# Recurrent prompt of the first mixer: a new order of one turn on TensorE, POOL and VectorE

## Chip, cores, metric

The kernel runs on one core of a Trainium2 chip, as one launch. The metric is the device time of an execution in microseconds (us), lower is better.

## What is computed

The reference is one inference step of a hybrid decoder trunk with two layers, for a prompt of 1024 tokens and for 8 samples of 8 tokens. Layer 0 mixes with forgetting attention and with an RWKV-7 recurrence, layer 1 with a gated delta rule; a gated feed-forward block with a short convolution follows each. The change lies in the RWKV-7 part of layer 0, for the prompt. There, per head of 64 columns (8 heads), the reference runs over the tokens:

```python
def step(S, inp):
    rt, wt, kt, vt, at, bt = inp
    sa = jnp.einsum('bhij,bhj->bhi', S, at)
    S = S * wt[:, :, None, :] + sa[..., None] * bt[:, :, None, :] + vt[..., None] * kt[:, :, None, :]
    return S, jnp.einsum('bhij,bhj->bhi', S, rt)
```

The decay `wt`, the gate and the vectors `at`, `bt` come from the shifted projection, with three low-rank products: `tanh(wd) @ w2`, `ad @ a2` and `sigmoid(gd) @ g2`. Each head's output is then normalised (mean and variance over its 64 columns), scaled, and gated.

## The kernel before

`rwkv_prompt` (from L2604) does not step through tokens. It takes the 1024 tokens as 8 blocks of 128, and within a block solves a unit triangular system of 128 rows per head. The inverse of that system is built in levels: 16x16 diagonal blocks by forward substitution on VectorE (`substitute`, L3258 on), then three levels that join blocks of 16, 32 and 64. Level q has two rounds of matmuls on TensorE, `product(t, q)` (L2842, L2844) and `join(t, q)` (L2861, L2863, L2866); ScalarE copies the product out of PSUM (L3033, L3035), and VectorE adds the joined part (`add_join`, L3278, L3280). For levels 0 and 1 POOL multiplies the matrix by a mask first (`level`, L3145).

Four blocks are under way at a time. The loop over `slots` runs once per turn on each engine, and in turn t an engine works on block t+2 (the elementwise part: shift, low-rank products, decays, keys, Gram matrix), on block t+1 (substitution), on block t (levels, second Gram matrices), on block t−1 (solve, outputs, state) and on block t−2 (the normalised output). `has(i)` leaves out what does not exist, so the full turns are those with all of it, and the last two turns have no block t+2.

The order inside a turn is written out by hand, one list per engine, and each engine takes its list in order. Semaphores tie the lists together. The steps that matter here:

- TensorE: `first_rhs` (L2875, L2880) makes the right-hand side of the system for block t−1 in PSUM bank 6; `solve` (L2898) multiplies by the inverse, into bank 7; `turn_y` (L2915) transposes the output of block t−2 into the same bank 7, so `solve` waits for ScalarE's copy of it (`store_y`, L3070). `turn_low` (L2759) transposes the low-rank inputs of block t+2, `lowrank` multiplies them: L2766 and L2768 for decay and `a`, L2771 for the gate. L2771 writes the bank that L2766 wrote, so it waits for VectorE's first `add_rank` (L3219). `cumulate` (L2777, L2780) sums the log decays and needs `logw_done` of VectorE. `outputs` (L2875 to L2908) forms the outputs and the next state. `grams2` (L2802) makes three more matrices, which VectorE masks; `turn_tilded` (L2794) transposes four tiles and `gram` (L2802) closes the turn.
- ScalarE: copies out of PSUM in the order of its list; at the end of a turn it copies the Gram matrix (L3026) and applies `tanh` to the next low-rank inputs (L2966, L2967).
- VectorE: `gate_low` (L3195) waits for that `tanh`; `scale_y` (L3325 to L3329), `add_rkv` (L3205 to L3209), substitution in three pieces, `sum_k` (L3213), `add_rank` (L3219), `decays` (L3225, L3228), `keys` (L3231 to L3240; L3240 reads what `cumulate` made), `centre`, `next_state` (L3306 to L3316), `mask2` (L3290, three masks LBr, LKa, LKr), `add_low` (L3191), `tilde` (L3245 to L3252), `sum_bonus` (L3256), `variance` (L3320).
- POOL: `root_y` (L3161), `level` (L3145), `root_k` (L3130), `bonus` (L3137, L3138), `scales` (L3153 to L3157).
- The queue of SP: as soon as the Gram matrix is copied it writes its diagonal blocks to memory (L2702, 8 transfers), reads them back in another layout (L2707) for the substitution, loads the rows of a later block, and writes the substituted blocks back (L2715 to L2724).

`turn_tilded` uses PSUM banks 4 and 5, into which the second of `grams2` wrote, and so waits for `mask2(t, 1)`:

```python
if n < 2:
    pe.wait_ge(s["gp_done"], i + 1)
    pe.wait_ge(s["expd"], 4 * i + 3)
    if i >= 2:
        pe.wait_ge(s["masked2"], 3 * (i - 2) + 2)
```

## Time and profile before

| | us |
|---|---|
| median of 3 runs | 4246.38 (4244.02 to 4256.14) |
| profiled execution | 4247.27 |
| its span | 4245.6 |
| TensorE busy in the span | 3726.1 |
| VectorE busy | 2307.8 |
| ScalarE busy | 1033.4 |
| POOL busy | 1298.7 |
| the stage of `rwkv_prompt`, 436.18 to 878.80 | 442.62 |
| TensorE busy in the stage | 344.97 |
| VectorE busy in the stage | 308.36 |

The profile is one execution. A busy time is the sum of an engine's instructions; DMA issues and waits do not count. The stage is found by the first and last instruction of its lines, and its engines' shares are read from it and not from the whole span, since the other stages have other limits. The clock of TensorE is shown as the share of full speed that was granted. A row's duration holds what an engine waits inside an instruction, and the bracket at a row's end is the idle time ahead of it with what ended it.

### The profile page before, as it was taken

The page shows a single profiled execution, that of the slowest core. Times are in us where ns is not written, and L with a number is a line of the kernel's source. Part 1 is how long each engine was busy: PE and PEld are TensorE (multiplying, and loading weights), DVE is VectorE, ACT ScalarE, POOL GpSimd, SP SyncE. Part 2 cuts the span into 40 slices and gives each one's busy share as a digit, 9 for nine tenths or more (in the row PEclk, how much of TensorE's full clock was granted, in tenths as well). Part 3 has the DMA queues.
Part 4 walks back from the last instruction along what each step waited for, and adds up shares of the span by engine and source line. Part 5 has one row for each costly group of instructions (what it writes and reads, how often), then busy time and mean ns, then how long its engine had stood idle before and what let it go on. Part 6 is the DMA issues. An engine that isn't in the chain of part 4 may idle for free. (4 is left out here: it accounts for less than half of the span.)

```text
span 4245.6 us, 64509 instructions
## 1 busy us (share of the span) xinstructions
PE 3726.1 (88%) x23773; PEld 3539.6 (83%) x23773; DVE 2307.8 (54%) x4107; ACT 1033.4 (24%) x1911; POOL 1298.7 (31%) x1034
## 2 busy tenths in 40 slices
PE   8998588865777989999998899858886999999997
PEld 8998377853656889999998899747876999999996
DVE  3155678634552256556565766137764266565654
ACT  2000233225774121111111222013541111111113
POOL 4221233223213332323332232224433333232321
PEclk9999699866888989999999999877886999999998
DMA  5254211022107411111110222223223211111101
GB/s 181 78 156 147 95 45 44 7 63 74 24 3 266 140 44 55 35 54 35 54 35 27 65 87 77 85 68 75 69 66 81 44 50 50 40 49 40 47 32 51
DMA packets 372301, 290.81 MB, mean 68 GB/s; under 512 B 100815, under 2 KB 338703, under 8 KB 371781
## 3 DMA queue, kind: packets, MB, share of 16 engines
q1 hardware_dynamic: 322072, 214.51, 17.6%
q10 hardware_dynamic: 44940, 57.32, 3.9%
q0 software_dynamic: 5120, 16.78, 1.1%
q8 instruction: 99, 1.62, 0.2%
q14 instruction: 70, 0.57, 0.0%
HBM read 216.46 MB, written 74.06 MB: 68 GB/s over the span
## 5 line engine op out<-in xcount | busy, mean ns | idle before, releaser
L1037 PE MATMUL fup_acc<-ffn_high,w_wh 128*128 128x364 f32 (+1 forms) x2112 | 700.8, 332 | 19.7 <-DVE ffn_low L1157 15.0
L1038 PE MATMUL fup_acc<-ffn_low,w_wh 128*128 128x364 f32 (+1 forms) x2112 | 699.0, 331 | 0.0
L1039 PE MATMUL fup_acc<-ffn_high,w_wl 128*128 128x364 f32 (+1 forms) x2112 | 698.6, 331 | 0.0
L1213 DVE TENSOR_TENSOR trunk_xT<-fup_dn,trunk_xT 128x364 f32<-128x364 f32 x528 | 282.6, 535 | 256.5 <-PE fup_dn L1069 256.5
L1037 PEld LDWEIGHTS fup_acc<-ffn_high,w_wh 128*128 128x128 f32 x2112 | 401.2, 190 | 23.3 <-issue 9.3
L1038 PEld LDWEIGHTS fup_acc<-ffn_low,w_wh 128*128 128x128 f32 x2112 | 401.3, 190 | 0.0
L1039 PEld LDWEIGHTS fup_acc<-ffn_high,w_wl 128*128 128x128 f32 x2112 | 401.1, 190 | 0.0
L1067 PE MATMUL fup_dn<-fup_gh,fup_dh 128*128 128x364 f32 (+1 forms) x1056 | 346.8, 328 | 0.0
L1068 PE MATMUL fup_dn<-fup_gl,fup_dh 128*128 128x364 f32 (+1 forms) x1056 | 346.2, 328 | 0.0
L1069 PE MATMUL fup_dn<-fup_gh,fup_dl 128*128 128x364 f32 (+1 forms) x1056 | 345.8, 327 | 0.0
L354 PE MATMUL p_acc<-p_wh,even_in_high 128*128 128x296 f32 (+1 forms) x936 | 281.9, 301 | 9.0 <-DVE even_in_low L393 6.4
L355 PE MATMUL p_acc<-p_wl,even_in_high 128*128 128x296 f32 (+1 forms) x936 | 282.2, 302 | 0.0
L356 PE MATMUL p_acc<-p_wh,even_in_low 128*128 128x296 f32 (+1 forms) x936 | 281.1, 300 | 0.0
L954 POOL TENSOR_TENSOR w_wl<-w_ws,w_wh 128x1024 fp32r<-128x1024 f32 x108 | 259.4, 2402 | 8.7
L1121 ACT ACTIVATE fup_conv<-fup_hp,fup_cur 128x1024 f32<-128x1024 f32 x88 | 109.6, 1245 | 577.1 <-DVE fup_hs L1188 577.1
L971 POOL COPY fup_cur<-ffn_taps 128x4 f32 (+1 forms) x88 | 16.4, 186 | 709.6 <-DVE fup_conv L1202 709.6
L1201 DVE SCALAR_TENSOR_TENSOR fup_conv<-fup_hp,fup_cur,fup_conv 128x1024 f32<-128x1024 f32 x176 | 225.4, 1280 | 3.1
L952 POOL CAST w_wh<-w_ws 128x1024 fp32r<-128x1024 f32 x108 | 126.8, 1174 | 318.1 <-PE fup_acc L1039 258.2
L1185 DVE TENSOR_TENSOR fup_hp<-fup_acc,fup_rs 128x364 f32<-128x364 f32 (+1 forms) x264 | 125.4, 506 | 158.1 <-PE fup_acc L1039 146.7
L1068 PEld LDWEIGHTS fup_dn<-fup_gl,fup_dh 128*128 128x128 f32 x1056 | 198.6, 188 | 0.0
L1067 PEld LDWEIGHTS fup_dn<-fup_gh,fup_dh 128*128 128x128 f32 x1056 | 198.2, 188 | 0.1
L1069 PEld LDWEIGHTS fup_dn<-fup_gh,fup_dl 128*128 128x128 f32 x1056 | 198.1, 188 | 0.0
(778 smaller groups left out, 8678.4 us busy)
## 6 DMA issues: line engine op xcount, KB each, us to landing
w_ws<-in_ffn_w_up SPq DMA_DIRECT2D x88, 512.0 KB, 4.0
fup_ds<-in_ffn_w_down SPq DMA_DIRECT2D x22, 1024.0 KB, 5.9
fs_kp<-in_cache_fox_k SPq DMA_DIRECT2D x64, 256.0 KB, 5.1
fs_vp<-in_cache_fox_v POOLq DMA_DIRECT2D x64, 256.0 KB, 5.2
ev<-p_o ACTq DMA_DIRECT2D x104, 148.0 KB, 1.8
p_ws<-in_ev_w_in SPq DMA_DIRECT2D x12, 1184.0 KB, 6.8
qkv<-gqkv_conv ACTq DMA_DIRECT2D x24, 544.0 KB, 2.7
w_ws<-in_od_w_in SPq DMA_DIRECT2D x24, 512.0 KB, 4.1
```

The source lines that it names most:

```text
L354: pe.matmul(ps, xh[:, k, cols], wh[:, b, k], start=(k == 0), stop=False)
L355: pe.matmul(ps, xh[:, k, cols], wl[:, b, k], start=False, stop=False)
L356: mm = pe.matmul(ps, xl[:, k, cols], wh[:, b, k], start=False, stop=(k == KD - 1))
L954: pool.tensor_tensor(wl[:, b], ws[:, b], wh[:, b], ALU.subtract).then_inc(low, 1)
L1037: pe.matmul(ps, wh[:, b, k], xh[:, k, c0:c0 + w_], start=(k == 0), stop=False)
L1038: pe.matmul(ps, wh[:, b, k], xl[:, k, c0:c0 + w_], start=False, stop=False)
L1039: mm = pe.matmul(ps, wl[:, b, k], xh[:, k, c0:c0 + w_], start=False, stop=(k == KD - 1))
L1067: pe.matmul(ps, dh[:, s, cols], gh[:, s, c0:c0 + w_], start=(s == 0), stop=False)
L1068: pe.matmul(ps, dh[:, s, cols], gl[:, s, c0:c0 + w_], start=False, stop=False)
L1069: mm = pe.matmul(ps, dl[:, s, cols], gh[:, s, c0:c0 + w_], start=False, stop=(s == 1))
L1201: dve.scalar_tensor_tensor(cp, hp[:, b, j:j + SEQ], cur[:, b, j:j + 1], cp, ALU.mult, ALU.add)
L1213: dve.tensor_tensor(xT[:, t, c0:c0 + w_], dn[m % 2][:, :w_], xT[:, t, c0:c0 + w_], ALU.add).then_inc(added, 1)
```

## The change

Four lists get another order; no operation is added, removed or altered.

- TensorE: `first_rhs` goes ahead of `product(t, 0)`; `turn_low` behind `turn_y`; `solve` ahead of `lowrank`.
- ScalarE: `copy_u0` goes ahead of `copy_product(t, 0)`, as TensorE's list wants it.
- POOL: the mask multiply of level 1 is made for block t at the front of its own turn, and not for block t+1 one turn ahead.
- VectorE: `add_join(t, 0)` goes ahead of `sum_k`; `mask2(t, 0)` ahead of `next_state`; `variance`, `add_join(t, 2)` and `add_low` go behind the masks, in this order, and `sum_bonus` behind them.

```diff
--- before.py
+++ after.py
@@ -2917,20 +2917,19 @@
 
             for t in slots:
                 new, now, old, gone = has(t + 2), has(t), has(t - 1), has(t - 2)
+                if old:
+                    first_rhs(t - 1)
                 if now:
                     product(t, 0)
-                if old:
-                    first_rhs(t - 1)
-                if new:
-                    turn_low(t + 2)
-                if now:
                     join(t, 0)
                 if gone:
                     turn_y(t - 2)
                 if new:
-                    lowrank(t + 2)
+                    turn_low(t + 2)
                 if old:
                     solve(t - 1)
+                if new:
+                    lowrank(t + 2)
                 if now:
                     product(t, 1)
                 if new:
@@ -3072,10 +3071,10 @@
             tanh_low(0)
             for t in slots:
                 new, now, old, gone = has(t + 2), has(t), has(t - 1), has(t - 2)
+                if old:
+                    copy_u0(t - 1)
                 if now:
                     copy_product(t, 0)
-                if old:
-                    copy_u0(t - 1)
                 if new:
                     copy_low(t + 2)
                 if gone:
@@ -3165,16 +3164,15 @@
             for q in range(2):
                 pool.tensor_tensor(last[q], last[q], par["mu"][:NB, last_cols[q]], ALU.mult).then_inc(s["last_mixed"], 1)
             for t in slots:
-                new, nxt, old = has(t + 2), has(t + 1), has(t - 1)
+                new, nxt, now, old = has(t + 2), has(t + 1), has(t), has(t - 1)
                 if has(t - 2):
                     root_y(t - 2)
+                if now:
+                    level(t, 1)
                 if nxt:
                     level(t + 1, 0)
                 if new:
                     root_k(t + 2)
-                if nxt:
-                    level(t + 1, 1)
-                if new:
                     bonus(t + 2)
                 if old:
                     scales(t - 1)
@@ -3340,11 +3338,10 @@
                     add_rkv(t + 2)
                 if nxt:
                     substitute(t + 1, 1, 7)
-                if new:
-                    sum_k(t + 2)
                 if now:
                     add_join(t, 0)
                 if new:
+                    sum_k(t + 2)
                     add_rank(t + 2)
                 if nxt:
                     substitute(t + 1, 7, 10)
@@ -3357,21 +3354,23 @@
                     add_join(t, 1)
                 if old:
                     centre(t - 1)
-                    next_state(t - 1)
                 if now:
                     mask2(t, 0)
+                if old:
+                    next_state(t - 1)
+                if new:
+                    tilde(t + 2)
+                if now:
+                    mask2(t, 1)
+                    mask2(t, 2)
+                if old:
+                    variance(t - 1)
+                if now:
+                    add_join(t, 2)
                 if has(t + 3):
                     add_low(t + 3)
                 if new:
-                    tilde(t + 2)
-                if now:
-                    add_join(t, 2)
-                    mask2(t, 1)
-                    mask2(t, 2)
-                if new:
                     sum_bonus(t + 2)
-                if old:
-                    variance(t - 1)
                 if has(t + 3):
                     gate_low(t + 3)
 
```

On TensorE, in the middle of a full turn, the order before is this (`rw_low` are the low-rank inputs, `rwt_wa` and `rwt_g` the low-rank weights, `rw_u` the solution, `rw_NL` the masked matrix of `product`):

```order
L2915 MATMUL rw_PS<-trunk_ident,rw_y 128x128 x4
L2766 MATMUL rw_PS<-rwt_wa,rw_lowT 128x512
L2768 MATMUL rw_PS<-rwt_wa,rw_lowT 128x512
L2771 MATMUL rw_PS<-rwt_g,rw_lowT 128x512
L2898 MATMUL rw_PS<-rw_u,trunk_xT 128x64 x8
L2842 MATMUL rw_PS<-trunk_xT,rw_NL 128x128 x8
L2777 MATMUL rw_PS<-rw_gp,rw_cen 128x512
```

And now:

```order
L2915 MATMUL rw_PS<-trunk_ident,rw_y 128x128 x4
L2759 MATMUL rw_PS<-trunk_ident,rw_low 128x128 x2
L2898 MATMUL rw_PS<-rw_u,trunk_xT 128x64 x8
L2766 MATMUL rw_PS<-rwt_wa,rw_lowT 128x512
L2768 MATMUL rw_PS<-rwt_wa,rw_lowT 128x512
L2771 MATMUL rw_PS<-rwt_g,rw_lowT 128x512
L2842 MATMUL rw_PS<-trunk_xT,rw_NL 128x128 x8
L2777 MATMUL rw_PS<-rw_gp,rw_cen 128x512
```

`turn_low` and the solve now stand ahead of the three low-rank products, and `product(t, 1)` right behind them.

On VectorE, at the end of a full turn, before (`rw_S` is the state, `rw_LBr`, `rw_LKa` and `rw_LKr` the masked matrices, `rw_low` the next low-rank inputs, `trunk_xT` the inverse):

```order
L3316 TENSOR_TENSOR rw_S<-rw_S,rw_ecs 128x512
L3290 COPY_PREDICATED rw_LBr<-trunk_tri,rw_PS 128x2x4x128
L3191 TENSOR_TENSOR rw_low<-rw_prv,rw_raw 128x256
L3245 TENSOR_TENSOR rw_e<-rw_cur,rw_e 128x512
L3249 TENSOR_TENSOR rw_bt<-rw_za,rw_e 128x512
L3250 TENSOR_TENSOR rw_kt<-rw_kf,rw_e 128x512
L3252 SCALAR_TENSOR_TENSOR rw_e<-rw_kk,rw_e 128x512
L3280 COPY trunk_xT<-rw_PS 64x4x64 x2
L3290 COPY_PREDICATED rw_LKa<-rw_strict,rw_PS 128x2x4x128
L3290 COPY_PREDICATED rw_LKr<-trunk_tri,rw_PS 128x2x4x128
L3256 TENSOR_REDUCE rw_bon<-rw_rk 128x8
L3320 TENSOR_REDUCE rw_s<-trunk_xT 128x8
```

And now (the lines behind the edits have moved up by one or two):

```order
L3288 COPY_PREDICATED rw_LBr<-trunk_tri,rw_PS 128x2x4x128
L3304 TENSOR_TENSOR rw_ecs<-rw_ecm 128x4
L3311 TENSOR_TENSOR rw_S<-rw_PS,rw_S 64x4x64 x2
L3314 TENSOR_TENSOR rw_S<-rw_S,rw_ecs 128x512
L3243 TENSOR_TENSOR rw_e<-rw_cur,rw_e 128x512
L3247 TENSOR_TENSOR rw_bt<-rw_za,rw_e 128x512
L3248 TENSOR_TENSOR rw_kt<-rw_kf,rw_e 128x512
L3250 SCALAR_TENSOR_TENSOR rw_e<-rw_kk,rw_e 128x512
L3288 COPY_PREDICATED rw_LKa<-rw_strict,rw_PS 128x2x4x128
L3288 COPY_PREDICATED rw_LKr<-trunk_tri,rw_PS 128x2x4x128
L3318 TENSOR_REDUCE rw_s<-trunk_xT 128x8
L3319 TENSOR_SCALAR rw_yv<-rw_s 128x8
```

The mask into `rw_LBr` is now ahead of the state, and `add_low` and the two copies into `trunk_xT` no longer stand between it and the other two masks.

On POOL, from `root_y` to `bonus`, before (`rw_NL` is what `level` makes):

```order
L3161 TENSOR_TENSOR rw_yr<-rw_yv,trunk_half 128x8
L3145 TENSOR_TENSOR rw_NL<-trunk_xT,rw_upper 128x512 x2
L3130 TENSOR_TENSOR rw_r<-rw_m,trunk_half 128x8
L3145 TENSOR_TENSOR rw_NL<-trunk_xT,rw_upper 128x512 x2
L3137 TENSOR_TENSOR rw_rk<-rw_cur,rw_kf 128x512
L3138 TENSOR_TENSOR rw_rk<-rw_rk,rwt_r_k 128x512
```

And now:

```order
L3160 TENSOR_TENSOR rw_yr<-rw_yv,trunk_half 128x8
L3144 TENSOR_TENSOR rw_NL<-trunk_xT,rw_upper 128x512 x4
L3129 TENSOR_TENSOR rw_r<-rw_m,trunk_half 128x8
L3136 TENSOR_TENSOR rw_rk<-rw_cur,rw_kf 128x512
L3137 TENSOR_TENSOR rw_rk<-rw_rk,rwt_r_k 128x512
```

All four multiplies of a turn now stand ahead of `root_k`, and `bonus` follows `root_k` directly.

## Rows read from the trace of the kernel before

**Rows 1.** Windows, two turns: start:end, length, busy per engine, granted clock, DMA share, GB/s
```profile
586.46:631.23 44.77, 37.22 (x327) 33.56 (x327) 39.85 (x73) 15.08 (x29) 17.06 (x13) 0.96 0.18 51
...
631.23:679.34 48.11, 40.12 (x326) 36.53 (x327) 38.05 (x73) 15.12 (x29) 15.96 (x13) 0.89 0.17 47
```

**Rows 2.** Waits inside the stage: who waited for whom, us in total, times, longest
```profile
DVE rw_gp L3240 <- PE rw_PS L2780: 19.4, 5, 5.4
...
PE rw_PS L2802 <- DVE rw_LBr L3290: 5.7, 7, 0.8
```

**Rows 3.** Timeline, VectorE, end of the short turn: start, us, engine, line, operation [idle, releaser]
```profile
623.22 0.42 DVE L3191 TENSOR_TENSOR rw_low<-rw_prv,rw_raw 128x256 f32<-128x256 f32 x1
...
625.96 0.74 DVE L3280 COPY trunk_xT<-rw_PS 64x256 f32<-64x256 f32 x2
...
626.62 1.27 DVE L3290 COPY_PREDICATED rw_LKa<-rw_strict,rw_PS 128x1024 f32<-128x1024 int32 x1
...
633.89 1.08 DVE L3195 TENSOR_SCALAR rw_low<-rw_low 128x128 f32<-128x128 f32 x1 [3.43 <-ACT rw_low L2967]
```

**Rows 4.** Timeline, VectorE, middle of the short turn
```profile
600.16 1.28 DVE L3219 TENSOR_TENSOR rw_za<-rw_PS,rwt_wa 128x512 f32<-128x512 f32 x2
...
605.09 1.65 DVE L3236 SCALAR_TENSOR_TENSOR rw_kf<-rw_kf,rw_cur 128x512 f32<-128x512 f32 x1
...
606.66 1.75 DVE L3237 TENSOR_TENSOR rw_za<-rw_kk,rw_za 128x512 f32<-128x512 f32 x1
```

**Rows 5.** Timeline, VectorE, the same place one turn later
```profile
650.52 0.69 DVE L3236 SCALAR_TENSOR_TENSOR rw_kf<-rw_kf,rw_cur 128x512 f32<-128x512 f32 x1
...
656.41 0.69 DVE L3240 TENSOR_TENSOR rw_gp<-rw_PS,rw_gp 128x512 f32<-128x512 f32 x1 [4.60 <-PE rw_PS L2780]
```

**Rows 6.** Timeline, POOL, middle of the short turn
```profile
604.84 3.02 POOL L3145 TENSOR_TENSOR rw_NL<-trunk_xT,rw_upper 128x512 f32<-128x512 f32 x2 [4.08 <-PE rw_PS L2842]
```

**Rows 7.** Timeline, VectorE, lead-in of the stage
```profile
449.42 0.68 DVE L3237 TENSOR_TENSOR rw_za<-rw_kk,rw_za 128x512 f32<-128x512 f32 x1
```

**Rows 8.** Timeline, POOL, lead-in of the stage
```profile
449.58 1.65 POOL L3137 TENSOR_TENSOR rw_rk<-rw_cur,rw_kf 128x512 f32<-128x512 f32 x1 [3.25 <-DVE rw_kf L3236]
```

**Rows 9.** Timeline, TensorE, first half of the short turn
```profile
596.25 1.02 PE L2766 MATMUL rw_PS<-rwt_wa,rw_lowT 128*128 128x512 f32 x2
...
600.89 1.12 PE L2771 MATMUL rw_PS<-rwt_g,rw_lowT 128*128 128x512 f32 x2 [2.76 <-DVE rw_za L3219]
...
601.86 1.90 PE L2898 MATMUL rw_PS<-rw_u,trunk_xT 128*128 128x64 f32 x16
```

**Rows 10.** Timeline, TensorE, first half of the next turn
```profile
646.32 1.22 PE L2771 MATMUL rw_PS<-rwt_g,rw_lowT 128*128 128x512 f32 x2 [3.41 <-DVE rw_za L3219]
...
647.34 3.51 PE L2898 MATMUL rw_PS<-rw_u,trunk_xT 128*128 128x64 f32 x16
...
650.64 3.63 PE L2842 MATMUL rw_PS<-trunk_xT,rw_NL 128*128 128x128 f32 x16
```

**Rows 11.** Timeline, TensorE, end of the short turn
```profile
628.04 1.06 PE L2794 MATMUL rw_PS<-trunk_ident,rw_e 128*128 128x128 f32 x8 [1.02 <-DVE rw_LKa L3290]
```

**Rows 12.** Timeline, TensorE, end of the last full turn and the turn behind it
```profile
770.32 1.94 PE L2794 MATMUL rw_PS<-trunk_ident,rw_e 128*128 128x128 f32 x8 [1.11 <-DVE rw_LKa L3290]
...
785.11 1.97 PE L2898 MATMUL rw_PS<-rw_u,trunk_xT 128*128 128x64 f32 x16 [0.77 <-ACT even_mix_rwT L3070]
...
788.16 2.02 PE L2842 MATMUL rw_PS<-trunk_xT,rw_NL 128*128 128x128 f32 x16 [1.08 <-issue]
```

**Rows 13.** Timeline, ScalarE, first half of the short turn
```profile
592.74 0.38 ACT L2973 COPY rw_lowT<-rw_PS 128x256 f32<-128x256 f32 x1
```

**Rows 14.** Windows, TensorE alone: start:end, length, busy, granted clock, DMA share, GB/s
```profile
647.34:654.11 6.77, 6.77 (x34) 0.51 0.00 0
...
785.11:791.11 6.00, 4.92 (x43) 1.00 0.00 1
...
803.00:814.00 11.00, 8.35 (x63) 0.56 0.13 13
```

## Prediction

> **What bounds the kernel now.** I went to the stage that the change edits, the first mixer's recurrent prompt, and cut it into turns. A turn here runs from the start of one `gram` on TensorE to the start of the next, and every turn issues the same work. The windows show what the reader has to see first: the same work takes 44.77 us in one turn and 48.11 us in the next [rows 1]. In the short turn VectorE is busy for 39.85 us of 44.77, so VectorE's chain sets the length, not TensorE. In the long turn TensorE has grown by 2.9 us of busy time for the same matmuls, at a granted clock of 0.89 in place of 0.96.
>
> The waits and the timeline say where. In both turns TensorE stands idle in front of the third low-rank product L2771, because the adds `add_rank` on VectorE come late: 2.76 us in the short turn [rows 9], 3.41 us in the long one [rows 10]. Behind the 2.76 us the solve L2898 takes 1.90 us; behind the 3.41 us it takes 3.51 us, and the granted clock over it and the product behind it is 0.51, the lower of the two levels, 1.2 GHz [rows 9, 10, 14]. `cumulate`, which stands behind both, is late by that much, and VectorE waits 4.60 us for it at L3240 [rows 5]. This wait comes 19.4 us in all in 5 places [rows 2]. Four of them are full turns like this one; the fifth is a short one in the lead-in.
>
> The end of a turn is a second chain. TensorE's `turn_tilded` waits for VectorE's `mask2(t, 1)`, which writes LKa, to free the PSUM banks [rows 11]; `gram`, ScalarE's copies and `tanh_low` follow, and VectorE then stands 3.43 us idle in front of `gate_low` [rows 3]. So what VectorE does ahead of LKa lengthens the turn, and what it does behind LKa fills that hole.
>
> **The change part by part.**
>
> *Solve ahead of the low-rank products.* The solve leaves the stretch between `add_rank` and `cumulate`. From the start of L2771 to the read at L3240 are 656.41 − 646.32 = 10.1 us in the long turn [rows 5, 10]. The solve takes 3.3 us out of that (647.34 to 650.64), and the product L2842 shrinks by half of its 3.5, by 1.75, if the clock stays up: 5.0 us remain. The idle time in front of L2771 now has the solve in it, so it falls into two pieces. Does the clock stay up then? The turn without low-rank work shows the pattern: TensorE waits 0.77 us, solves, waits 1.08 us [rows 12], and the granted clock over these 6 us is 1.00 [rows 14]. I take the wait as gone: four turns at 4.60 us, **−18.4**. Bounds: −18.4, and −18.4 + 10 if the clock falls all the same (first rival).
>
> What the solve costs where it now stands: L2766 started at 596.25 [rows 9]. `turn_low` is two transposes, 0.26 us by the eight of 1.06 us [rows 11], and moves behind `turn_y`, so `turn_y` ends at 596.0. The solve needs ScalarE's copy of `turn_y`, since both use PSUM bank 7. That wait is 0.77 us where nothing stands between [rows 12]; here ScalarE first waits for `turn_low`, 0.26, and copies it, 0.38 [rows 13]. So the solve starts at 597.4 and, with 1.9 us, ends at 599.3. The two low-rank products, 0.97 us each by the step from L2771 to L2898 [rows 9], end at 601.2. VectorE came to the second `add_rank` at 600.16 + 0.64 = 600.8 [rows 4]. It now waits 0.4 us, in six turns: **+2.4** (0 if ScalarE answers faster, twice that if slower). L2771 then starts at about 601.2 and `cumulate` is ready at 606.2.
>
> *Right-hand side first.* `first_rhs` only changes places with `product(t, 0)`; both stand ahead of `join(t, 0)`, and their sum is the same. Nothing.
>
> *The second level's mask multiply on POOL goes to the front of its turn.* In the short turn it runs 604.84 to 607.86 [rows 6], and the two VectorE operations beside it take 1.65 and 1.75 us [rows 4]. One turn later, with POOL idle there, L3236 takes 0.69 us [rows 5]. POOL's `bonus` follows at once in its place, but it waits for L3236's result. In the lead-in that very pair stands: VectorE's L3237 starts at 449.42 and takes 0.68 us, while POOL, issued at 449.58, is the one that takes longer [rows 7, 8]. So the short turn gains 0.96 + 1.07, **−2.0** (at least 0.96; nothing in turns where POOL was late already). VectorE reaches L3240 at 608.4 − 2.0 + 0.4 = 606.8, after `cumulate`: the sum holds with 0.6 us to spare. `product(t, 1)` now needs the multiply of its own turn, which POOL issues at the turn's front, ahead of `product(t, 0)`'s.
>
> *VectorE's masks.* `add_low`, 0.42 us, and the two copies of `add_join(t, 2)`, 0.66 us up to LKa, go behind LKa [rows 3], into the 3.43 us hole. 1.08 us in six turns, **−6.5**; all of it is gain as long as the hole holds them, and it does. `mask2(t, 0)` ahead of `next_state` leaves VectorE's sum as it is, but frees `grams2` earlier. That wait is 5.7 us over 7 turns [rows 2] and is hidden by LKa in all but the last two, where VectorE is idle: **−1.6** (0 to −1.6). `sum_k` behind `add_join(t, 0)` is a swap on one engine. POOL's `root_k` behind it is not needed before `keys`, several operations later.
>
> *What the earlier `grams2` takes back.* TensorE idles longer ahead of `turn_tilded`, since its own work ends sooner. At one turn end the clock was low there, and L2794 took 1.94 us in place of 1.06 [rows 11, 12]. This stands on the chain from LKa to `gram`. I charge it at every turn end: 0.88 x 6, **+5.3** (0 to 5.3).
>
> Sum: −18.4 + 2.4 − 2.0 − 6.5 − 1.6 + 5.3 = −20.8. The profiled execution took 4247.27 us, so 4226.5. The median shown is 0.9 us lower: **4226 us**.
>
> **The rivals.**
>
> *Short idles do not keep the clock up.* Then product and `cumulate` run at 1.2 GHz behind the two pieces. The product adds 1.75 us and `cumulate` as much again at most, less the 0.6 us to spare: 1.2 to 2.8 us, 2.0 taken, in five turns: 4236 us. For it: 2.76 us left the clock up and 3.41 us did not, so the point lies close. Against it: rows 12 and 14. The Trainium skill's page "TensorE: Matmul & The Clock Gate" (A second HAM failure mode: psum-queue depth-cycling) says that frequent small idles between groups of matmuls can make the clock swing as a long idle does; by that rule this rival would be the likely case. The one stretch of this trace that has the pattern [rows 14] does not agree.
>
> *The collision on POOL moves and does not go.* The pair of multiplies at the turn's front now meets `scale_y` and `add_rkv`. One of them lasts 1.5 us [rows 6]; with that lost per turn the sum is worse by 9 us: 4235 us. The Trainium skill's page "SBUF — State Buffer" (Who interferes with whom) states that VectorE with two SBUF inputs and GpSimd exclude each other for a whole instruction, and whichever is issued second waits. Rows 4 and 5 agree, and by it the change in order moves the loss and does not remove it. Against it: the front of the turn has the `gate_low` hole beside it.
>
> *Slower: a low clock at the front of the turn.* The solve ahead of the low-rank products takes away the 2.76 us by which TensorE was early [rows 9]. Now every microsecond that it loses between `gram` and the solve is lost by VectorE. One stretch here is low for 11 us at 0.56 [rows 14], which costs 11 x 0.44 = 4.8 us. It lies at the end of a turn without low-rank work, and reaches over the next product. If the longer idle ahead of `turn_tilded` brings that to six turns, it costs 29 us: 4255 us, and with the first rival 4265. It decides from the point where the granted clock falls below 1.00 while `first_rhs` and `product(t, 0)` run.
>
> *The waits were not on the path.* The block transfers behind `gram` could hold VectorE anyway and nothing would move: 4246 us. Against it: 4.60 us of idle VectorE in the middle of a turn in which it has no other hole of that kind.
>
> **How the numbers follow.** Forecast 0.60, clock rival 0.14, POOL rival 0.12, slower rival 0.08 (half of it with the first on top), no effect 0.06. The forecast alone spans 4217 (no charge at `turn_tilded`, no wait of the solve, 1 us for the pieces of an operation) to 4235. Both middle rivals together give 4245; I stop at 4243. A measurement can tell about 0.3% from no change, 12.7 us: faster means below 4233.6. That takes nine tenths of the forecast and a third of the two middle rivals, 0.63; slower is half of the slower rival and a little, 0.05; the rest is 0.32.
>
> **What would show it.** Right: no wait of 4 us at VectorE's read of `cumulate`; solve at 1.9 us in all turns; turns of 42 to 45 us, all alike; the hole ahead of `gate_low` near 2 us. Wrong: a clock near 0.5 over product and `cumulate`; `scale_y` or `add_rkv` above 1.7 us each; VectorE waiting above 1 us at `add_rank`; or `first_rhs` twice as long as now, which would be the slower rival.

## The result and the profile after

The changed kernel takes 4220.7 us (median of 19 runs, 4212.31 to 4235.71), the kernel before 4245.73 in the same comparison (19 runs, 4229.03 to 4257.2). The ratio is 0.9945 with a 95% interval of 0.9933 to 0.9956, so 18.7 to 28.4 us less. The prediction said 20.8 us less and 4226 us.

The profiled execution after took 4212.31 us, and is the shortest of its 19 runs; 35 us lie between it and the one shown of before. Only the stage is compared here, from the start of POOL's multiply at L3166 (436.18 us before) to that of SP's store of the state: 442.61 us before, 419.24 now, **23.4 us less**. The windows of two full turns after, which answer to [rows 1] (length, busy of TensorE, its weight loads, VectorE, ScalarE, POOL, then granted clock, DMA share, GB/s):

```profile
579.57:622.34 42.77, 38.81 (x327) 34.94 (x327) 38.07 (x73) 14.97 (x29) 16.83 (x12) 0.92 0.18 53
622.34:665.00 42.66, 37.27 (x326) 33.55 (x326) 37.94 (x74) 15.01 (x29) 17.89 (x13) 0.96 0.19 54
```

The five turns that have both new low-rank work and a solve are called full below (the first of them only lacks an output block to normalise). They now have one length: 42.86, 42.77, 42.66, 42.72 and 42.34 us, where before they lay between 44.8 and 49.3. The view of waits inside the stage (who waited for whom, us in total, times, longest) answers to [rows 2]:

```profile
DVE rw_gp L3238 <- PE rw_PS L2780: 1.5, 2, 0.8
...
DVE rw_za L3217 <- PE rw_PS L2768: 0.9, 4, 0.4
```

The wait on `cumulate` was 19.4 us in five places. 1.5 us are left, both in turns that are not full. The wait that was to come in its place, behind the solve at the second `add_rank`, is 0.9 us in four places.

The timeline of one turn after shows where the steps stand, first VectorE and POOL, which answer to [rows 3 to 6]:

```profile
582.24 0.23 DVE L3193 TENSOR_SCALAR rw_low<-rw_low 128x128 f32<-128x128 f32 x1 [3.63 <-ACT rw_low L2966]
...
585.57 1.76 DVE L3204 TENSOR_TENSOR rw_vv<-rw_prv,rw_raw 128x512 f32<-128x512 f32 x1
587.37 1.64 DVE L3207 TENSOR_TENSOR rw_kk<-rw_cur,rwt_k_k 128x512 f32<-128x512 f32 x1
...
594.45 0.69 DVE L3217 TENSOR_TENSOR rw_za<-rw_PS,rwt_wa 128x512 f32<-128x512 f32 x1 [0.17 <-PE rw_PS L2768]
...
598.80 0.69 DVE L3234 SCALAR_TENSOR_TENSOR rw_kf<-rw_kf,rw_cur 128x512 f32<-128x512 f32 x1
599.41 0.68 DVE L3235 TENSOR_TENSOR rw_za<-rw_kk,rw_za 128x512 f32<-128x512 f32 x1
600.13 0.69 DVE L3238 TENSOR_TENSOR rw_gp<-rw_PS,rw_gp 128x512 f32<-128x512 f32 x1
...
617.29 1.30 DVE L3288 COPY_PREDICATED rw_LKa<-rw_strict,rw_PS 128x1024 f32<-128x1024 int32 x1
578.86 2.49 POOL L3144 TENSOR_TENSOR rw_NL<-trunk_xT,rw_upper 128x512 f32<-128x512 f32 x2
584.65 3.81 POOL L3144 TENSOR_TENSOR rw_NL<-trunk_xT,rw_upper 128x512 f32<-128x512 f32 x2 [3.31 <-PE rw_PS L2842]
```

VectorE reads `cumulate`'s result (600.13) with no wait, 20.56 us behind the turn's start; before it was 22.0 in the short turn and 24.3 to 26.4 in the four long ones. The keys that ran beside POOL take 0.69 and 0.68 us. POOL's multiplies for level 1, the ones that the change moved, run from 578.86, while VectorE stands idle ahead of `gate_low`. Those for level 0 of the next block run from 584.65 beside `add_rkv`, two of whose operations take 1.76 and 1.64. From the read to LKa are 17.16 us, before 18.2.

TensorE in the same turn, two ends of turns, and the turn behind the last full one, which answer to [rows 9 to 12]:

```profile
575.23 1.94 PE L2794 MATMUL rw_PS<-trunk_ident,rw_e 128*128 128x128 f32 x8 [2.50 <-DVE rw_LKa L3288]
...
590.67 1.97 PE L2898 MATMUL rw_PS<-rw_u,trunk_xT 128*128 128x64 f32 x16 [1.04 <-ACT even_mix_rwT L3069]
592.47 1.08 PE L2766 MATMUL rw_PS<-rwt_wa,rw_lowT 128*128 128x512 f32 x2
...
594.34 1.12 PE L2771 MATMUL rw_PS<-rwt_g,rw_lowT 128*128 128x512 f32 x2
595.30 1.95 PE L2842 MATMUL rw_PS<-trunk_xT,rw_NL 128*128 128x128 f32 x16
...
661.82 1.06 PE L2794 MATMUL rw_PS<-trunk_ident,rw_e 128*128 128x128 f32 x8 [0.93 <-DVE rw_LKa L3288]
...
765.27 3.76 PE L2842 MATMUL rw_PS<-trunk_xT,rw_NL 128*128 128x128 f32 x16 [2.64 <-issue]
```

The 2.76 us and more of idle time ahead of L2771 are gone in this turn (1.27 and 0.52 us are left in two other full ones); 1.04 us stand ahead of the solve, which takes 1.97 us, and the product behind it 1.95. `turn_tilded` is slow at one turn end (1.94) and not at another (1.06). The last row is one the prediction did not have: in the turn behind the last full one the product runs at the low clock (granted clock 0.50) and takes 3.76 us, where it took 2.02 before [rows 12].

### The profile page after: what moved, and what is told of

Read it like the earlier page. It is cut to its first block and busy times, and to the rows that moved or that the text cites. A ratio compares the mean times of both kernels' runs of the same rounds, so it can differ in the third digit from the quotient of the medians.

```text
span 4210.7 us, 64509 instructions
## 1 busy us (share of the span) xinstructions
PE 3712.0 (88%) x23773; PEld 3525.0 (84%) x23773; DVE 2304.4 (55%) x4107; ACT 1033.6 (25%) x1911; POOL 1306.1 (31%) x1034
## 5 line engine op out<-in xcount | busy, mean ns | idle before, releaser
L1037 PE MATMUL fup_acc<-ffn_high,w_wh 128*128 128x364 f32 (+1 forms) x2112 | 700.4, 332 | 19.2 <-DVE ffn_low L1157 14.5
```

The source lines that it names most:

```text
L1037: pe.matmul(ps, wh[:, b, k], xh[:, k, c0:c0 + w_], start=(k == 0), stop=False)
```

## The experiments

The theory was the prediction's: the idle time ahead of L2771 drops TensorE's clock over solve and product, `cumulate` is late, VectorE waits; the three lists each take out one piece. The rivals were that TensorE's list does all of it, that VectorE's and POOL's do, and that only the solve's own 1.9 us left the path. Each list of the change was run alone, each pair of lists, and then single steps. The diffs of the single lists and of the pairs are hunks of the change, which stands ahead of the prediction (turned round for the pairs), so only some of their moves are shown.

**TensorE's and ScalarE's lists alone** (against before):

```diff
+                if old:
+                    first_rhs(t - 1)
...
-                    lowrank(t + 2)
+                    turn_low(t + 2)
                 if old:
                     solve(t - 1)
+                if new:
+                    lowrank(t + 2)
```

> The kernel before with the change's lists on TensorE and ScalarE alone; VectorE and POOL keep their old order. Theory (the wait on cumulate comes from the idle ahead of L2771, behind which solve and product ran at the low clock): no wait of 4 us at VectorE's read of cumulate in any full turn, solve near 2 us in all turns, all turns alike at 44 to 45 us. POOL's level-1 multiply now falls on VectorE's keys in every turn (1 to 2 us each), since product and cumulate are earlier in every turn. Together 8 to 15 us below the kernel before. Rival A (the order on TensorE carries all of the gain): 19 us or more below before. Rival B (VectorE's and POOL's lists carry it, the waits were not on the path): 0 to 3 us below before.

Measured: 0.9998 (0.9981 to 1.0014) of before, stage 445.96 us: nothing. Yet no full turn waits on `cumulate` any more. The timeline shows in one turn what took the wait's place, and in another what POOL does:

```profile
597.00 1.90 PE L2766 MATMUL rw_PS<-rwt_wa,rw_lowT 128*128 128x512 f32 x2
598.70 1.91 PE L2768 MATMUL rw_PS<-rwt_wa,rw_lowT 128*128 128x512 f32 x2
...
598.94 0.69 DVE L3218 TENSOR_TENSOR rw_za<-rw_PS,rwt_wa 128x512 f32<-128x512 f32 x1 [0.98 <-PE rw_PS L2766]
600.65 0.69 DVE L3218 TENSOR_TENSOR rw_za<-rw_PS,rwt_wa 128x512 f32<-128x512 f32 x1 [1.01 <-PE rw_PS L2768]
...
650.10 1.50 DVE L3227 TENSOR_SCALAR rw_za<-rw_za 128x512 f32<-128x512 f32 x1
651.63 1.64 DVE L3230 SCALAR_TENSOR_TENSOR rw_kf<-rw_za,rwt_k_a 128x512 f32<-128x512 f32 x1
...
655.23 0.69 DVE L3239 TENSOR_TENSOR rw_gp<-rw_PS,rw_gp 128x512 f32<-128x512 f32 x1
649.84 2.88 POOL L3144 TENSOR_TENSOR rw_NL<-trunk_xT,rw_upper 128x512 f32<-128x512 f32 x2 [2.29 <-PE rw_PS L2842]
```

From `decays` to the read of `cumulate` the long turns of before take 7.7 to 8.9 us, 4.3 to 5.4 of them the wait. Here they take 5.5 and not 3.4, since the product is early and with it POOL's multiply, which meets VectorE in every turn: 2.05 us of each of the four waits go back, 8.2 in all. The rest goes where TensorE's clock is low at another place: in this turn over the two low-rank products (1.90, 1.91), and VectorE waits 0.98 and 1.01 us at `add_rank`. With that, the stretch from the substitution to `decays` is longer in three turns, by 5.9 us together. And at the ends of turns `turn_tilded` takes 1.94 us in four of five full turns, which lengthens the way from LKa to `gram` by 4.3 us over six turns:

```profile
627.77 1.94 PE L2794 MATMUL rw_PS<-trunk_ident,rw_e 128*128 128x128 f32 x8 [0.87 <-DVE rw_LKa L3289]
```

8.2, 5.9 and 4.3 are 18.4 of the 18.6 us that the four waits had. The collision with `add_rkv` stands here too, though POOL's list is the old one:

```profile
590.10 1.76 DVE L3205 TENSOR_TENSOR rw_vv<-rw_prv,rw_raw 128x512 f32<-128x512 f32 x1
...
589.17 3.81 POOL L3144 TENSOR_TENSOR rw_NL<-trunk_xT,rw_upper 128x512 f32<-128x512 f32 x2 [5.43 <-PE rw_PS L2842]
```

These are the level-0 multiplies, which wait for `product(t, 0)`. It starts 3.82 us behind the turn's start, 1.09 before, since `first_rhs` now stands ahead of it.

The windows of 10 us from the tenth microsecond of each full turn (length, TensorE's busy time, granted clock, DMA share, GB/s) have the clock at 0.83 in three of five turns here; in the kernel after all five are at 1.00:

```profile
594.10:604.10 10.00, 8.13 (x39) 0.83 0.39 158
642.14:652.14 10.00, 8.26 (x50) 1.00 0.47 181
```

```profile
589.57:599.57 10.00, 8.95 (x54) 1.00 0.40 162
632.34:642.34 10.00, 8.44 (x51) 1.00 0.45 176
```

**POOL's list alone** (against before):

```diff
+                if now:
+                    level(t, 1)
...
-                if nxt:
-                    level(t + 1, 1)
```

> The kernel before with the change's list on POOL alone. Theory: the long turns keep the solve at 3.5 us behind an idle of over 2.8 us ahead of L2771, and VectorE's wait of about 4 us at the read of cumulate; keys are free of collisions (0.7 us each) but that gain turns into a longer wait; in the short turn the keys win 2 us only if cumulate is early there. 0 to 6 us below before. Rival (the collision on POOL is the larger part of the gain): 10 us or more below before, turns below 45 us.

Measured: 1.0012 (1.0000 to 1.0024), stage 448.00, 5.4 us longer. The keys are free of POOL, so VectorE's short turn is gone, but the time goes into the wait: five full turns wait 4.25 to 5.55 us, where four did before. VectorE's read in one and TensorE in the next but one:

```profile
613.40 0.69 DVE L3239 TENSOR_TENSOR rw_gp<-rw_PS,rw_gp 128x512 f32<-128x512 f32 x1 [4.25 <-PE rw_PS L2780]
...
699.24 1.12 PE L2771 MATMUL rw_PS<-rwt_g,rw_lowT 128*128 128x512 f32 x2 [3.46 <-DVE rw_za L3218]
700.20 3.16 PE L2898 MATMUL rw_PS<-rw_u,trunk_xT 128*128 128x64 f32 x16
```

**VectorE's list alone** (against before):

```diff
-                if has(t + 3):
-                    add_low(t + 3)
...
+                if now:
+                    add_join(t, 2)
+                if has(t + 3):
+                    add_low(t + 3)
```

> The kernel before with the change's list on VectorE alone. Theory: from the read of cumulate to LKa becomes shorter by 1.08 us in six turns (add_low and two copies go behind it, into the idle ahead of gate_low), the wait of about 4 us at the read of cumulate stays in the long turns: 4 to 9 us below before. Rival (what VectorE wins ahead of LKa is given back at the wait on cumulate, since TensorE's order is unchanged): 0 to 2 us below before, with the waits longer by 1 us each.

Measured: 0.9999 (0.9987 to 1.0011), stage 437.87, 4.7 us shorter in its trace; the timed runs show none of the 4 to 9 us that were expected. The read to LKa is 17.2 to 17.3 us, 1.0 shorter as predicted, four full turns wait 4.3 to 4.6 us on `cumulate`, and the stretch from LKa to `gram` is 0.8 to 1.2 us longer in three turns, since TensorE idles 2.5 us ahead of `turn_tilded` there. In the last part of the stage (from the end of the last full turn) TensorE's wait for LBr, 1.6 us before, is gone, as the step of `mask2(t, 0)` said. The part is 1.6 us shorter, which is less than two executions of one kernel differ by there (3.9 us, see the end).

**The solve back behind the low-rank products** (against after):

```diff
-                if old:
-                    solve(t - 1)
                 if new:
                     lowrank(t + 2)
+                if old:
+                    solve(t - 1)
```

> The kernel after with one step undone: the solve stands behind the three low-rank products again. Theory (clock): TensorE idles over 2.7 us in one piece ahead of L2771, the solve then takes 3.5 us and product(t,1) 3.6 us in most full turns, and VectorE waits 3 to 4 us at its read of cumulate: 12 to 20 us above the kernel after, turns of 45 to 46.5 us. Rival (the change only took the solve's own 1.9 us out of the path, and the clock stays up whatever the order): solve at 1.9 us, waits of 0 to 1 us, 0 to 5 us above the kernel after, turns of 43 to 43.5 us.

Measured: 0.9988 (0.9975 to 1.0002) of before; stage 431.07, 11.8 us above the kernel after. One step undone takes back four fifths of the gain in the timed runs and half of it in the trace. TensorE in two turns, and VectorE's read in each:

```profile
641.00 1.13 PE L2771 MATMUL rw_PS<-rwt_g,rw_lowT 128*128 128x512 f32 x2 [2.96 <-DVE rw_za L3217]
641.96 3.04 PE L2898 MATMUL rw_PS<-rw_u,trunk_xT 128*128 128x64 f32 x16
...
688.21 1.13 PE L2771 MATMUL rw_PS<-rwt_g,rw_lowT 128*128 128x512 f32 x2 [2.02 <-DVE rw_za L3217]
689.18 1.89 PE L2898 MATMUL rw_PS<-rw_u,trunk_xT 128*128 128x64 f32 x16
...
651.11 0.69 DVE L3238 TENSOR_TENSOR rw_gp<-rw_PS,rw_gp 128x512 f32<-128x512 f32 x1 [4.61 <-PE rw_PS L2780]
694.70 0.69 DVE L3238 TENSOR_TENSOR rw_gp<-rw_PS,rw_gp 128x512 f32<-128x512 f32 x1 [0.99 <-PE rw_PS L2780]
```

This splits the 4.6 us of a long turn. With the clock up, the solve in this place costs 0.99 us (four turns of five here); with the clock down, 4.61 us. So in this trace 1.0 us is the order, and 3.6 us are the clock. I had expected low turns to be most of five; it was one. The solve's place is then not all that keeps the clock up: this kernel differs from the one without TensorE's and ScalarE's lists (below, four of five turns with waits above 4 us) only in `first_rhs`, `turn_low` and `copy_u0`, and the idle time ahead of L2771 is 1.3 to 3.0 us here, 2.7 to 3.9 there. The prediction gave these moves no part in the clock. One trace of each does not settle it, and the timed runs of the two do not differ (0.9988 and 0.9981).

**Pairs of lists.** TensorE with POOL, without VectorE's list (against after, on VectorE):

```diff
+                    next_state(t - 1)
...
+                if has(t + 3):
+                    add_low(t + 3)
```

> The kernel before with the change's lists on TensorE, ScalarE and POOL; VectorE keeps its old list. So far the single lists gave nothing: TensorE's alone took the wait on cumulate away, but POOL's level-1 multiply then fell on VectorE's keys or decays in every turn (5.5 us from decays to the read of cumulate, in place of 3.4 without it). Theory (the two lists need each other: TensorE's removes the wait, POOL's the collision that stands behind it): no wait on cumulate, 3.5 us from decays to the read, 18 us from there to LKa as before, turns of 43.5 to 45 us; 12 to 18 us below the kernel before. Rival (VectorE's list is what holds the turn together, since without it TensorE's clock is low ahead of turn_tilded and over the front): turns of 46 us or more, 0 to 6 us below before.

TensorE with VectorE, without POOL's list (against after, on POOL):

```diff
-                if now:
-                    level(t, 1)
...
+                if nxt:
+                    level(t + 1, 1)
```

> The kernel after with POOL's list undone (TensorE, ScalarE and VectorE changed). Theory: no wait on cumulate, from the read to LKa 17.2 us as in the kernel after, but POOL's level-1 multiply falls on keys or decays in every turn, 2.0 us each in six turns: turns of 44.5 to 46 us, 9 to 16 us above the kernel after. Rival (the collision only moves and costs as much at the front of the turn in the kernel after): within 3 us of the kernel after.

POOL with VectorE, without TensorE's and ScalarE's lists (against after, on TensorE):

```diff
+                if new:
+                    turn_low(t + 2)
...
-                if new:
-                    lowrank(t + 2)
```

> The kernel after with TensorE's and ScalarE's lists undone (POOL and VectorE changed). Theory: the idle ahead of L2771 is over 2.8 us in all turns, since VectorE's keys without a collision leave the turn no short form; solve 3.5 us, waits on cumulate of 4.2 to 5.5 us in five turns, turns of 46.5 to 47.5 us: 0 to 6 us below the kernel before, 18 to 24 above the kernel after. Rival (VectorE's and POOL's lists together shorten the turn by themselves): 10 us or more below before.

Measured, with the single lists beside them. The six turns are the five full ones and the one ahead of them (before from 495.68 to 774.56), the last part is all behind them; us of one trace each, and the ratio to before of the timed runs:

| lists changed | six turns | last part | stage | ratio (95%) |
|---|---|---|---|---|
| none | 278.88 | 104.23 | 442.61 | 1 |
| TensorE | 278.20 | 108.52 | 445.96 | 0.9998 (0.9981 to 1.0014) |
| POOL | 282.50 | 106.30 | 448.00 | 1.0012 (1.0000 to 1.0024) |
| VectorE | 276.17 | 102.61 | 437.87 | 0.9999 (0.9987 to 1.0011) |
| TensorE, POOL | 262.14 | 108.61 | 430.15 | 0.9964 (0.9953 to 0.9976) |
| TensorE, VectorE | 264.97 | 102.01 | 426.00 | 0.9956 (0.9941 to 0.9971) |
| POOL, VectorE | 279.07 | 102.51 | 439.76 | 0.9981 (0.9970 to 0.9991) |
| all three | 255.83 | 105.48 | 419.24 | 0.9945 (0.9933 to 0.9956) |

In no single list is there a gain that the timed runs can tell; all three together give 23.4 us of stage. Both pairs with TensorE's list get most of it, and their traces go by the theory: without POOL's list the six turns are 9.1 us longer than in the kernel after, since 2.0 us from `decays` to the read come back in every turn (5.5 in place of 3.4); without VectorE's they are 6.3 us longer, 3.5 of it from the read to LKa (1.0 in most turns) and 3.2 ahead of the read. Part of the latter is that POOL's level-1 multiplies come later there (0.91 us behind `gram` in three turns) and hold up `gate_low`, 0.83 us in place of 0.23 to 0.36; the substitution starts 0.6 to 0.7 us later in these turns. What the missing list costs is read from the traces; the timed runs tell the kernel after from the pair without VectorE's list only at the edge of the intervals, and not from the pair without POOL's, where 9 to 16 us had been expected and the stage has 6.8. Without TensorE's list the waits of 4.3 to 5.4 us are back in four of five turns, and the kernel is 8 us below before, where 0 to 6 were expected.

The row that contradicts is in the last part. It is 3.5 us longer with POOL's list beside the other two than without it (105.48 against 102.01). Without it the product behind the last full turn waits 0.54 us and runs at full clock:

```profile
774.65 2.02 PE L2842 MATMUL rw_PS<-trunk_xT,rw_NL 128*128 128x128 f32 x16 [0.54 <-issue]
```

With it the wait is 2.64 and the product takes 3.76. In that turn no `bonus` stands between the multiplies and `scales`, so `scales` falls on the first rows of the substitution; two of them take 0.64 and 1.13 us in place of about 0.15. The transfer they wait for is 0.65 us later, and the add that the product needs starts 2.1 us later behind the turn's start (14.4 in place of 12.3): 0.65 by the transfer, 1.46 by the two rows, which the timeline shows as

```profile
761.44 1.13 DVE L3264 TENSOR_TENSOR rw_subP<-rw_subN,rw_subX 64x4 f32<-64x4 f32 x1
```

for the second. So 1.46 us of the delay are shown to come from POOL's order. The transfer's 0.65 are not, nor is the low clock over the product: with POOL's old list it is low there too in the run with TensorE's list alone (3.59 us behind a wait of 1.51) and in the first execution of the kernel that follows (3.64 behind a wait of 0.64).

**The idle time filled, the order of before kept** (against before; two matmuls into a bank that the solve overwrites, run twice):

```diff
+                if i > 2:
+                    if i > 3:
+                        pe.wait_ge(s["mixed"], i - 3)
+                    for n in range(2):
+                        pe.matmul(PS[:, 7, :], lowT[:, 0, :], par["wa2"][:, n, :], start=True, stop=True)
                 pe.wait_ge(s["za_done"], 2 * i + 1)
```

> The kernel before with its order unchanged and two matmuls added in every turn, between L2768 and L2771 on TensorE, in the idle time there. They write PSUM bank 7, which the solve overwrites, and take work out of nothing. Theory (the wait on cumulate comes from the clock, which falls because TensorE stands idle there): with the idle split and filled by 1.9 us of work, the solve takes 1.9 us in every turn and product(t,1) 2.0, the wait on cumulate is under 1 us in every full turn, all turns are like the short one of the kernel before, near 44.8 us, with the level-1 multiply falling on VectorE's keys; 8 to 15 us below the kernel before. Rival (the clock falls for another reason, by the turn's total work or an earlier stretch): solve 3.5 us and waits of 4 us stay in at least three turns, 0 to 4 us around the kernel before.

> The same kernel as in the run with the two added matmuls, a second execution of it. Its first trace showed three of five full turns without a wait on cumulate and two with 4.6 and 5.7 us. Theory A (the added work takes the wait away wherever the idle left is about 1 us, and the two others were chance: the profiled execution was among the longest of its runs): other turns wait, or fewer of them, 0 to 2 of five; stage 433 to 443 us. Theory B (the pattern belongs to the kernel): the same two turns wait, by the same 4.6 and 5.7 us.

Measured: 0.9981 (0.9968 to 0.9994), stage 443.57 in the first trace and 433.45 in the second. In the first, three full turns of five have no wait on `cumulate` and two have 4.61 and 5.67 us; in the second none has one. The same turn in the first and in the second (L2776 is before's L2771, L2903 the solve):

```profile
643.99 1.13 PE L2776 MATMUL rw_PS<-rwt_g,rw_lowT 128*128 128x512 f32 x2 [1.61 <-DVE rw_za L3224]
644.96 2.87 PE L2903 MATMUL rw_PS<-rw_u,trunk_xT 128*128 128x64 f32 x16
```

```profile
643.08 1.13 PE L2776 MATMUL rw_PS<-rwt_g,rw_lowT 128*128 128x512 f32 x2 [1.74 <-DVE rw_za L3224]
644.04 1.89 PE L2903 MATMUL rw_PS<-rw_u,trunk_xT 128*128 128x64 f32 x16
```

Added work that nobody needs, in the idle time, takes the wait away in eight of ten full turns with the order unchanged; without it one of five is free of it, and in all four kernels with TensorE's old order and no added work (before, POOL's list, VectorE's list, both) three of twenty have no wait above 4 us. So the wait hangs on the clock, and the clock on what TensorE does in that stretch. It does not win as much as the change does: the solve still stands in the way, and POOL meets the keys in each turn that does not wait. Theory A of the second run holds: the pattern is not the kernel's.

**One multiply behind `scales`** (against after):

```diff
-                if nxt:
-                    level(t + 1, 0)
...
                     scales(t - 1)
+                if nxt:
+                    level(t + 1, 0)
```

> The kernel after with one of POOL's two level multiplies, that of level 0 for block t+1, moved behind scales; that of level 1 for block t stays at the front. Theory: the multiply met scale_y and add_rkv at no cost, since the transfer of subN lands no sooner (9.3 us behind gram), so add_rkv at 0.7 us each shows as a wait for subN of 1 to 2 us and the full turns stay at 42.3 to 43.2 us; in the turn behind the last full one scales no longer meet the substitution and the last part of the stage is 1 to 3 us shorter. 0 to 4 us below the kernel after. Rival (the collision with add_rkv is on the path): full turns 1 us or more shorter each.

Measured: 0.9957 (0.9944 to 0.9970), stage 423.42, 4.2 us above the kernel after in its trace; the expected gain did not come. In the turn behind the last full one the moved multiply now falls on the same two rows of the substitution, which take 1.01 and 1.02 us, and the last part stays at 105.65. But the run settles what the collision with `add_rkv` costs. VectorE at the front of a turn:

```profile
588.01 0.69 DVE L3204 TENSOR_TENSOR rw_vv<-rw_prv,rw_raw 128x512 f32<-128x512 f32 x1
588.73 0.69 DVE L3207 TENSOR_TENSOR rw_kk<-rw_cur,rwt_k_k 128x512 f32<-128x512 f32 x1
...
591.23 0.15 DVE L3264 TENSOR_TENSOR rw_subP<-rw_subN,rw_subX 64x1 f32<-64x1 f32 x1 [1.81 <-DMA rw_subN<-rw_blocks_d]
```

`add_rkv` is free of POOL, and VectorE waits the 1.8 us for the block transfer instead: the substitution starts 9.35 us behind `gram`, in the kernel after 9.36. The collision lies under the transfer and costs little there (the substitution starts at most 0.2 us later in any full turn of the kernel after); behind `scales` the multiply costs 0.55 us of the way from the read to LKa (17.7 in place of 17.2).

**Two tries to go below the kernel after.** The first had both multiplies behind `scales`, and these moves (on TensorE, then on VectorE, against after):

```diff
-                    join(t, 0)
                 if gone:
                     turn_y(t - 2)
                 if new:
                     turn_low(t + 2)
+                if now:
+                    join(t, 0)
...
+                if new:
+                    sum_k(t + 2)
                 if nxt:
                     substitute(t + 1, 1, 7)
...
-                    sum_k(t + 2)
```

> The kernel after with three more moves: TensorE's turn_y and turn_low ahead of join(t, 0); VectorE's sum_k ahead of the first piece of the substitution and add_join(t, 0) behind it; POOL's two level multiplies behind scales, so that they meet no add_rkv. Theory: the solve starts without its wait of 1.04 us, add_rkv runs at 0.7 us in place of 1.7 each, turns of 41.5 to 42.3 us in place of 42.7; 3 to 8 us below the kernel after. Rival (the transfer of subN bounds the front of the turn, so that what add_rkv wins becomes a wait for it, and the multiplies behind scales meet the substitution): 0 to 5 us above the kernel after.

The second had the same moves, with only the level-0 multiply behind `scales` (on POOL, against the first):

```diff
+                if now:
+                    level(t, 1)
...
-                    level(t + 1, 1)
```

> The kernel after with the level-0 multiply behind scales, as in the run beside it, and the moves that the first attempt had: TensorE's turn_y and turn_low ahead of join(t, 0), VectorE's sum_k ahead of the first piece of the substitution and add_join(t, 0) behind it. Theory: sum_k fills the wait for subN, the way from the substitution to the decays becomes 6.5 us in place of 7.2 to 7.7, and the masks and joins lose half as much to POOL as with both multiplies behind scales (0.5 in place of 1.0 us): turns of 41.4 to 42.2 us, last part 103 to 104.5 us, 3 to 9 us below the kernel after. Rival (TensorE's idle times grow as VectorE gets shorter and its clock falls at turn_tilded or over gram in some turns, 0.9 us each, and subN follows): turns as in the first attempt, 42 to 44 us, no gain over the kernel after.

Measured: 0.9941 (0.9923 to 0.9958) and 0.9943 (0.9931 to 0.9956), stages 420.23 and 419.13: no difference from the kernel after in either. The piece that `sum_k` took is gone (6.5 us from the substitution to `decays`, 7.2 to 7.8 after), the best turn of the second is 41.48 us, but 0.5 to 1.0 us come back behind the read, in two full turns of five in each trace the substitution starts 10.2 to 10.5 us behind `gram` (its transfer is late; one such turn in the kernel after), and in some the stretch from LKa to `gram` is 5.0 to 5.7 us in place of 4.6, as it is in three of the kernel after. The rival's account fits these rows; it was not tested further.

## Why the prediction was right, step by step

The forecast held: range, sign, and the mechanism of four of its six terms. That the sum is so near has luck in it. In the trace the six turns gave −23.05 us, where their terms add up to −19.2, the last part +1.25, where −1.6 was said, and the lead-in, for which there was no term, −1.57. Within the six turns the way from the turn's start to the read got 20.6 us shorter (18.0 by the terms), from the read to LKa 3.5 shorter (6.5), and from LKa to `gram` 1.06 longer (5.3). Term by term:

- **Wait on `cumulate`, −18.4.** Gone in all five full turns. In the seven kernels that have the solve ahead of the low-rank products, none of 35 full turns waits 4 us; in the five that have it behind and no filling, 18 of 25 do. The read came 20.55 to 20.88 us behind the turn's start in four turns (19.93 in the first); the working gave 606.8, which is 20.3. The sum booked the whole 4.60 us to the solve's place, and that was too simple: 2.05 of it are won only because POOL's multiply left the keys, which the run with TensorE's list alone shows. The term of −2.0 for POOL was priced in one short turn, with "nothing in turns where POOL was late already"; with the wait gone every turn is such a short turn, and undoing POOL's list costs 9.1 us over six. The sum came out right because all three lists changed; for any part of the change it would have been wrong.
- **The solve's new place, +2.4.** Foreseen at 597.4, 10.94 us behind the turn's start; it starts at 11.10, behind a wait of 1.04 us for ScalarE. VectorE's wait at the second `add_rank` is 0.17 us here and 0.9 in all; from the substitution to `decays` three full turns are 0.4 to 0.5 us longer, 1.25 together, about half of the charge.
- **POOL, −2.0.** The keys are free. The rival (the collision moves) does not hold in the full turns after: the moved level-1 multiplies lie in the hole ahead of `gate_low` (578.86 to 581.35, `gate_low` at 582.24), as the prediction argued against it; in three turns they end 0.2 to 0.3 us beyond it, and `gate_low` takes at most 0.36. A sign that it had named for being wrong did come, an operation of `add_rkv` above 1.7 us. But that is the level-0 multiply, which met `gate_low` and `scale_y` before (1.09 and 1.77 us, now 0.23 and 0.68) and is late because `first_rhs` goes first, a move that the prediction put at nothing. It costs at most 0.2 us a turn. Where VectorE's list is missing the rival has a part: with POOL's list alone the substitution starts 0.5 to 0.7 us later than before in three turns. The Trainium skill's page "SBUF — State Buffer" (Who interferes with whom) says that such a pair excludes each other for a whole instruction; the rows at 584.65 and 585.57 agree (1.76 us, and 0.69 in the run with one multiply moved away), and that run shows that this need not cost time. One place in the kernel after does not agree: `add_low`, with two inputs in SBUF, starts at 577.61, 0.49 us into POOL's `root_y` of 1.76 us, and takes 0.41.
- **VectorE's masks, −6.5.** 0.8 to 1.2 us in each full turn, 5.3 in five, where 1.08 each was said, and the hole of 2.5 to 3.6 us held them. The sixth, ahead of the full ones, lost 1.8 us instead: POOL's multiplies fall on its substitution, and LKa waits for the second of `grams2`, as the row below shows. The term came to −3.5.

```profile
531.31 1.30 DVE L3288 COPY_PREDICATED rw_LKa<-rw_strict,rw_PS 128x1024 f32<-128x1024 int32 x1 [1.46 <-PE rw_PS L2802]
```

- **`turn_tilded`, +5.3: mis-sized.** This is the term that failed in the full turns. It charged 0.88 us at every turn end; two of six ran at 1.06, and from LKa to `gram` the six turns grew by 1.06 us in all (30.46 against 29.40), 4.2 less than charged. With TensorE's list alone, where four of five full turns ran at 1.94, the growth is 4.3 us. The two other misses inside the six turns, 2.6 us more won ahead of the read and 3.0 less ahead of LKa, nearly cancel.
- **`mask2(t, 0)` in the last two turns, −1.6: overrun.** The wait that it priced, TensorE for LBr, is gone from the last part, with VectorE's list alone and with the whole change. But the last part is 1.25 us longer in the trace, where POOL's order delays the product by 1.46 us in a turn without `bonus`, and the product ran at the low clock. The working looked at POOL's queue in full turns alone. As two executions of one kernel differ by 3.9 us in this part, the sign of the whole part is not shown.

Of the rivals, that short idles do not keep the clock up falls for this kernel, as far as one trace shows it: 1.04 us ahead of the solve left the granted clock at 1.00 in four of four full turns, and the fifth, without that wait, is at 1.00 too. The Trainium skill's page "TensorE: Matmul & The Clock Gate" (A second HAM failure mode: psum-queue depth-cycling) tells of a kernel whose clock swings because TensorE idles often and briefly between groups of matmuls; this stretch of the kernel after does not agree. But TensorE's list alone has the same wait of 1.04 us in four turns and fell to 0.83 in three of them, so the margin is small. That is also where the slower rival appeared, a low clock on the front of the turn that VectorE pays for at once: 2.0 us in such a turn, and not in the changed kernel. Why the clock holds there and not with TensorE's list alone is open; the turns are 3 to 5 us longer in that one, and no run separates this from the other differences. That the waits were not on the path falls with the lengths of the turns.

## What to carry to other kernels

A wait that is removed uncovers what ran for free beside it: price the next thing in line in every place where the wait stood, and expect that parts of a reordering measure as nothing alone and as much together, so try them jointly before dropping one. Where an engine idles ahead of work on the longest chain, move useful work of its own into the idle time: that wins the order and the clock at once. Go through the first and last turns of a loop apart from the full ones, since lists lose entries there and neighbours change.

## What was not expected of the hardware

The length of one idle time does not tell whether the clock falls behind it. Without TensorE's list, 3.36 us of idle time left the solve at full speed; with VectorE's list alone, 2.05 us did not:

```profile
743.65 1.12 PE L2771 MATMUL rw_PS<-rwt_g,rw_lowT 128*128 128x512 f32 x2 [3.36 <-DVE rw_za L3218]
744.61 1.90 PE L2898 MATMUL rw_PS<-rw_u,trunk_xT 128*128 128x64 f32 x16
```

```profile
739.35 1.13 PE L2771 MATMUL rw_PS<-rwt_g,rw_lowT 128*128 128x512 f32 x2 [2.05 <-DVE rw_za L3219]
740.31 2.76 PE L2898 MATMUL rw_PS<-rw_u,trunk_xT 128*128 128x64 f32 x16
```

So the prediction's reading, that the point lies between 2.76 and 3.41 us, was a reading of two turns and does not hold. And two executions of one kernel, that with the filled idle time, differ by 10.1 us in this stage alone (443.57 and 433.45): 6.2 in the six turns, two of which had the wait in the first execution alone, and 3.9 in the last part. A single trace shows which turns fell in that execution, not which turns fall.
